# Query and key projections of five head pairs moved into the attention, and the first FFN weight loaded by casting loads

**Profile.** One profiled execution on the slowest core, in us unless ns is written; L12 is line 12 of the kernel. 1 busy time (PEld: TensorE's weight loads), 2 busy tenths in 40 slices (PEclk: granted clock), 3 DMA queues, 4 the chain that ended last, 5 costly groups with the idle time before them and its releaser, 6 DMA issues.

```text
span 4120.3 us, 59806 instructions; the slowest of 8 cores (4067.9 to 4120.3 us)
## 1 busy us (share of the span) xinstructions
PE 3427.3 (83%) x21152; PEld 1664.7 (40%) x21152; DVE 1896.4 (46%) x2692; ACT 1343.8 (33%) x1903; POOL 555.1 (13%) x460
## 2 busy tenths in 40 slices
PE   1767958873799999998969995887189999999998
PEld 0434534431344444444435553443034444444444
DVE  3434448774343434343324544877244444443442
ACT  0212356682122222221113334668122222222221
POOL 1764000003202353345000000000000000000000
PEclk7888976797999999999989997679599999999999
DMA  8786356547734767876334435444623443333322
GB/s 224 162 192 162 116 156 137 126 125 228 155 129 143 170 179 206 196 145 194 107 132 157 133 118 155 112 107 114 205 74 115 129 133 103 123 123 125 119 90 77
DMA packets 444657, 586.33 MB, mean 142 GB/s; under 512 B 119608, under 2 KB 377912, under 8 KB 437688
## 3 DMA queue, kind: packets, MB, share of 16 engines
q1 hardware_dynamic: 416048, 451.15, 36.5%
q0 software_dynamic: 19104, 97.78, 13.0%
q10 hardware_dynamic: 9216, 33.56, 2.0%
HBM read 544.09 MB, written 128.74 MB: 163 GB/s over the span
## 4 chain that ended last, share of the span: by engine, by line
PE 67%; DVE 10%; DMA 10%; issue 5%; ACT 5%; SPq 2%; DVEq 0%; another core or an unknown queue 0%; ACTq 0%
PE psall L865 29%; PE psall L879 14%; PE psall L689 6%; PE psall L838 5%; PE psall L699 3%; ACT ET L1017 3%; DMA xt<-x 2%; DVE acc L1338 2%; DMA adaw<-w_ada 2%; PE psall L731 2%; DVE PT L1316 1%; DVE PT L1309 1%; DMA Vd<-v_scr 1%; PE psall L764 1%; PE psall L680 1%
## 5 line engine op out<-in xcount | busy, mean ns | idle before, releaser
L865 PE MATMUL psall<-hT,wis 128*128 128x512 bf16 x5632 | 1259.8, 383 | 52.2 <-DMA wis<-wi_scr 32.6
L865 PEld LDWEIGHTS psall<-hT,wis 128*128 128x128 bf16 x5632 | 552.9, 99 | 725.6 <-issue 79.9
L879 PE MATMUL psall<-wosb,actb 128*128 128x512 bf16 x2816 | 637.6, 387 | 52.3 <-DVE actb L1439 46.9
L1439 DVE TENSOR_TENSOR actb<-psall,sil 128x512 bf16<-128x512 f32 x352 | 243.3, 691 | 937.1 <-ACT sil L1099 937.0
L1017 ACT ACTIVATE ET<-psall 128x1024 bf16<-128x1024 f32 (+3 forms) x528 | 497.6, 962 | 191.6 <-PE psall L731 119.1
L1099 ACT ACTIVATE sil<-psall 128x512 f32<-128x512 f32 x352 | 210.0, 597 | 1036.1 <-PE psall L865 1035.6
L879 PEld LDWEIGHTS psall<-wosb,actb 128*128 128x128 bf16 x2816 | 276.6, 99 | 397.4 <-issue 91.6
L689 PE MATMUL psall<-hT,winb 128*128 128x512 bf16 x1536 | 345.3, 387 | 42.6 <-ACT qst L981 36.8
L838 PE MATMUL psall<-wout_sb,mx 128*128 128x512 bf16 x1024 | 246.4, 384 | 45.4 <-DVE rsm L1391 40.2
L764 PE MATMUL psall<-PT,Vd 128*64 128x128 bf16 (+3 forms) x1536 | 202.3, 295 | 78.7 <-DVE acc L1338 37.1
L1309 DVE TENSOR_TENSOR PT<-ET,BA 128x1024 bf16<-128x1024 bf16 (+2 forms) x288 | 183.6, 637 | 136.3 <-ACT ET L1017 133.8
(11 more groups left out here) (119 smaller groups left out, 3309.4 us busy)
## 6 DMA issues: line engine op xcount, KB each, us to landing
wis<-wi_scr SPq DMA_DIRECT2D x160, 1024.0 KB, 8.0
qk_scr<-qst SPq DMA_DIRECT2D x192, 128.0 KB, 2.4
acc<-rec_scr SPq DMA_DIRECT2D x24, 1024.0 KB, 10.1
adaw<-w_ada POOLq DMA_DIRECT2D x96, 256.0 KB, 5.0
wi_scr<-w_ffn_in POOLq DMA_DIRECT2D x16, 1408.0 KB, 20.7
xt<-x SPq DMA_DIRECT2D x8, 2048.0 KB, 18.2
adaw<-w_ada POOLq DMA_DIRECT2D x32, 512.0 KB, 8.0
mx<-mix_scr SPq DMA_DIRECT2D x16, 1024.0 KB, 8.8
```

Source lines behind the costliest of these rows:

```text
L865: mm = e.matmul(pb[(j % 2) * 2 + gi], lhsT=wis[N % 2][:, gi, k, (j % 4) * 128:(j % 4) * 128 + 128], rhs=hT3[:, k, :], start=(k == 0), stop ...
L879: mm = e.matmul(pb[4 + g % 2], lhsT=actb[:, j, s * 128:(s + 1) * 128], rhs=wosb[:, j, nh * 512:(nh + 1) * 512], start=(j == 0), stop=(j == ...
L1439: e.tensor_tensor(out=actb[:, j, :], in0=pb[(j % 2) * 2 + 1], in1=sil[J % 2][:, :], op=ALU.mult).then_inc(s_act, 1)
```

**Old kernel.**

| | us |
|---|---|
| median of 3 runs | 4139.25 (4137.52 to 4587.27) |
| profiled execution, its own time | 4121.8 |
| its span, slowest core | 4120.3 |
| spans of the eight cores | 4067.9 to 4120.3 |
| granted clock of the eight cores | 0.907 to 0.916 |

**Reference program.**

```python
# S = 4096, D = 1024, 6 heads of 64 in mixer A, 6 in mixer C, d_ff = 2816, two layers
for l in range(2):
    mod = silu(c) @ w_ada[l] + b_ada[l]
    sh1, sc1, g1, sh2, sc2, g2 = split(mod, 6)
    h = rmsnorm(x, norm_mix[l]) * (1 + sc1) + sh1
    z = h @ w_in[l]                                   # 1024 -> 2560
    qa, ka, va, ub, qc, kc, vc = split(z)             # 384 x 3, 256, 384 x 3
    oa = rmsnorm(dilated_mixture_attention(qa, ka, va), norm_a_out[l])   # dilations 1, 4, 16
    ob = multiscale_pool(ub, w_pool[l], pool_scale[l])
    oc = rmsnorm(neighbourhood_attention(qc, kc, vc, rpb[l]), norm_c_out[l])
    x = x + g1 * (concat([oa, ob, oc]) @ w_out[l])
    h2 = rmsnorm(x, norm_ffn[l]) * (1 + sc2) + sh2
    gate, up = split(h2 @ w_ffn_in[l], 2)             # 1024 -> 2 x 2816
    x = x + g2 * ((silu(gate) * up) @ w_ffn_out[l])
return rmsnorm(x, norm_final)
```

**Patch.** The projection stage keeps the pooling block, both value blocks and the query and key block of the first pair. It also stores the modulated, transposed input (hT) to DRAM. During each of the first five pairs of the attention the next pair's queries and keys are projected: 16 units of eight matmuls, each into one PSUM bank, on hT tiles loaded again from DRAM (1 MB, two buffers) and with a weight slice of 256 columns from a casting load; ScalarE or VectorE writes the result into QT or KT. To make room the exponential and weight tiles go from four to three buffers, the neighbourhood sums from two pairs of banks to three banks in turn, and the normalised output from one whole row to two quarters. The output weight is written to DRAM and loaded again for the FFN stage. The DRAM casts of layer 0's w_ffn_in are gone: the first FFN tile gets it by casting loads straight into its weight buffers, and each buffer is then stored to DRAM for the seven other tiles.

```diff
-QK_COLS = (0, 128, 256, 384, 512, 640, 1408, 1536, 1664, 1792, 1920, 2048)
-Q_SCALE = (0.125, 0.125, 0.125, 1.0, 1.0, 1.0, 0.125, 0.125, 0.125, 1.0, 1.0, 1.0)
+
+Q_COL = (0, 128, 256, 1408, 1536, 1664)
+K_COL = (384, 512, 640, 1792, 1920, 2048)
+FIRST = ((0, 1152, 256), (256, 0, 128), (384, 384, 128), (512, 768, 384), (896, 2176, 384))
+FW = 1280
...
-    qk_scr = dscr("qk_scr", [12, 128, S_], BF16)
+    qk_scr = dscr("qk_scr", [2, 128, S_], BF16)
+    hT_scr = dscr("hT_scr", [8, 128, 8 * 512], BF16)
...
-    ET = [sb("ET%d" % i, [128, 2, 512], BF16) for i in range(4)]
-    PT = [sb("PT%d" % i, [128, 2, 512], BF16) for i in range(4)]
+    ET = [sb("ET%d" % i, [128, 2, 512], BF16) for i in range(3)]
+    PT = [sb("PT%d" % i, [128, 2, 512], BF16) for i in range(3)]
...
+    mixst = [sb("mixst%d" % i, [128, 1024], BF16) for i in range(2)]
+    hTr = [sb("hTr%d" % i, [128, 8, 512], BF16) for i in range(NHT)]
+    wq = [sb("wq%d" % i, [128, 8, 256], BF16) for i in range(2)]
...
+    UNIT_AT = ([{2 + u * 14 // 5: u for u in range(16)}, {2 + u * 7 // 3: u for u in range(16)}])
+    unit_on_act = []
+    for p in range(5):
+        for gi in sorted(UNIT_AT[p // 3]):
+            unit_on_act.append(gi >= 16 if p < 3 else UNIT_AT[1][gi] % 2 == 1)
...
-                e.wait_ge(s_winc, 16 * 8)
-                for part, (c0, c1) in enumerate(((0, 1408), (1408, PW))):
-                    e.dma_start(out=winb[:, :, c0:c1], in_=win_scr[:, c0:c1].rearrange("(k p) c -> p k c", p=128)).then_inc(s_win[1][part], 16)
+                e.wait_ge(s_winc, 16 * 5)
+                e.dma_start(out=winb[:, :, :], in_=win_scr.rearrange("(k p) c -> p k c", p=128)).then_inc(s_win[1], 16)
...
+                if tt + 2 < 8:
+                    load_x(tt + 2)
+                e.wait_ge(s_hT, 4 * (l * 8 + tt + 1))
+                e.dma_start(out=hT_scr[tt], in_=hTs[tt % 2][:, :, :].rearrange("p k n -> p (k n)")).then_inc(s_hst[tt % 2], 16)
...
-                for ci in range(12):
+                for ci in range(2):
...
+            def load_h(n):
+
+                N = l * 40 + n
+                if N >= NHT:
+                    e.wait_ge(s_qp, 2 * (N - NHT + 1))
+                e.dma_start(out=hTr[N % NHT][:, :, :], in_=hT_scr[n % 8].rearrange("p (k n) -> p k n", k=8)).then_inc(s_hr[N % NHT], 16)
...
+                if p < 5:
+                    for n in range(4, 7):
+                        load_h(p * 8 + n)
+                        if p == 0:
+                            load_rp(n - 2)
+                if p > 0:
+                    store_mix(p - 1, (0, 1))
+                if p < 3:
+                    e.wait_ge(s_pv, l * NG + PAIR_BASE[p] + 32)
+                    if p < 2:
+                        load_v(p + 1, 1)
+                    else:
+                        load_vc(1)
+                if p == 0:
+                    load_rp(5)
+                if p < 5:
+                    load_h(p * 8 + 7)
+                if p > 0:
+                    store_mix(p - 1, (2, 3))
+                if p < 4:
+                    load_h(p * 8 + 8)
+                    load_h(p * 8 + 9)
+                if p < 3:
+                    e.wait_ge(s_pv, l * NG + PAIR_BASE[p] + 48)
+                    if p < 2:
+                        load_v(p + 1, 2)
...
+            if l == 1:
+                e.wait_ge(s_wic, 16 * 8)
+                load_quad(0)
+                load_quad(1)
...
-                for q in range(2, 6):
-                    load_quad(tt * 6 + q)
+                if l == 0 and tt == 0:
+
+                    for q in range(6):
+                        e.wait_ge(s_wif[q % 2], 32 * (q // 2 + 1))
+                        w = 512 if q < 5 else 256
+                        for gi in range(2):
+                            e.dma_start(out=wi_scr[0][:, gi * DFF + q * 512:gi * DFF + q * 512 + w].rearrange("(k p) c -> p k c", p=128), in_=wis[q % 2][:, gi, :, 0:w]).then_inc(s_wis[q % 2], 16)
+                    for i in range(2):
+                        e.wait_ge(s_wis[i], 96)
+                else:
+                    for q in range(2, 6):
+                        load_quad(tt * 6 + q)
...
-                for ci in range(12):
-                    if tt == 0 and ci == 6:
-                        e.wait_ge(s_win[l][1], (128, 16)[l])
+                for ci in range(2):
                     bank_free(g)
                     for k in range(8):
-                        mm = e.matmul(pb[2 + g % 6], lhsT=winb[:, k, QK_COLS[ci]:QK_COLS[ci] + 128], rhs=hT[:, k, :], start=(k == 0), stop=(k == 7))
+                        mm = e.matmul(pb[2 + g % 6], lhsT=winb[:, k, 256 + ci * 128:384 + ci * 128], rhs=hT[:, k, :], start=(k == 0), stop=(k == 7))
                     mm.then_inc(s_p1, 1)
                     g += 1
...
+            def pair_step(p, u):
+
+                n = p * 16 + u
+                N = l * 40 + p * 8 + u // 2
+                if u == 0:
+                    e.wait_ge(s_wq[p % 2], 32 * ((0, 3)[l] if p % 2 == 0 else (0, 2)[l]) + 32 * (p // 2 + 1))
+                if u % 2 == 0:
+                    e.wait_ge(s_hr[N % NHT], 16 * (N // NHT + 1))
+                if n > 0:
+                    na, nd = unit_count(n - 1)
+                    if unit_on_act[n - 1]:
+                        e.wait_ge(s_qeA, l * unit_count(79)[0] + na)
+                    else:
+                        e.wait_ge(s_qeD, l * unit_count(79)[1] + nd)
+                c0 = (u % 2) * 128
+                for k in range(8):
+                    mm = e.matmul(pb[7], lhsT=wq[p % 2][:, k, c0:c0 + 128], rhs=hTr[N % NHT][:, k, :], start=(k == 0), stop=(k == 7))
+                mm.then_inc(s_qp, 1)
...
-                    bo, bd = pb[4 + 2 * (n % 2)], pb[5 + 2 * (n % 2)]
+                    if opens and n >= 1:
...
             for i in range(2, NG):
                 scores(i)
                 values(i - 2)
+                p, gi = pair_of(i)
+                if p < 5 and gi in UNIT_AT[p // 3]:
+                    pair_step(p, UNIT_AT[p // 3][gi])
...
+            def pair_evict(p, u):
+                n = p * 16 + u
+                if not unit_on_act[n]:
+                    return
+                e.wait_ge(s_qp, l * 80 + n + 1)
+                dst = (QT, KT)[u % 2][(p + 1) % 2]
+                e.activation(out=dst[:, (u // 2) * 512:(u // 2 + 1) * 512], in_=pb[7], func=AF.Copy, scale=(0.125, 1.0)[u % 2]).then_inc(s_qeA, 1)
...
-        for part, (c0, c1) in enumerate(((0, 1408), (1408, PW))):
-            for k in range(8):
-                e.dma_start(out=winb[:, k, c0:c1], in_=w_in[0, k * 128:(k + 1) * 128, c0:c1]).then_inc(s_win[0][part], 16)
+        for o, c, w in FIRST:
+            e.dma_start(out=winb[:, :, o:o + w], in_=w_in[0, :, c:c + w].rearrange("(k p) c -> p k c", p=128)).then_inc(s_win[0], 16)
...
-                if n % 4 == 3:
-
-                    r = n // 4
-                    e.dma_start(out=wi_scr[0, r * 128:(r + 1) * 128, :], in_=w_fi[0, r * 128:(r + 1) * 128, :]).then_inc(s_wic, 16)
...
+            def load_wq(p):
+
+                if p >= 2:
+                    e.wait_ge(s_qp, l * 80 + 16 * (p - 1))
+                for j, c in enumerate((Q_COL[p + 1], K_COL[p + 1])):
+                    e.dma_start(out=wq[p % 2][:, :, j * 128:(j + 1) * 128], in_=w_in[l, :, c:c + 128].rearrange("(k p) c -> p k c", p=128)).then_inc(s_wq[p % 2], 16)
...
+                for q in range(6):
+                    w = 512 if q < 5 else 256
+                    if q >= 2:
+                        e.wait_ge(s_fi, quad_done(q - 2))
+                        e.wait_ge(s_wis[q % 2], 32 * (q // 2))
+                    for gi in range(2):
+                        e.dma_start(out=wis[q % 2][:, gi, :, 0:w], in_=w_fi[0, :, gi * DFF + q * 512:gi * DFF + q * 512 + w].rearrange("(k p) c -> p k c", p=128)).then_inc(s_wif[q % 2], 16)
...
-                            for r in range(8):
-                                e.dma_start(out=win_scr[r * 128:(r + 1) * 128, :], in_=w_in[1, r * 128:(r + 1) * 128, :]).then_inc(s_winc, 16)
+                            for o, c, w in FIRST:
+                                e.dma_start(out=win_scr[:, o:o + w], in_=w_in[1, :, c:c + w]).then_inc(s_winc, 16)
```

More of the change, by code:

```diff
@@ L169, in pool_pieces @@
     return out
+NHT = 2
 def build_nc():
@@ L345, in build_nc, with unit_count @@
     MIX_ROW = (0, 1, 2, 5, 6, 7)
-    NP1 = 22 + 7 * 26 + 4
+    NP1 = 12 + 7 * 16 + 4
+    UNIT_AT = ([{2 + u * 14 // 5: u for u in range(16)}, {2 + u * 7 // 3: u for u in range(16)}])
[3 more added lines that the diff above has]
+            unit_on_act.append(gi >= 16 if p < 3 else UNIT_AT[1][gi] % 2 == 1)
+    def unit_count(n):
+        a = sum(unit_on_act[:n + 1])
+        return a, n + 1 - a
     def pair_of(i):
@@ L444, in sync_engine @@
             for tt in range(8):
-                for ci in range(12):
+                if tt + 2 < 8:
[3 more added lines that the diff above has]
+                for ci in range(2):
```

(64 more changed lines are left out.)

205 lines of the change are left out of this document (100 added, 105 removed).

**Estimate beforehand.** TensorE was taken to bound layer 1's projection, and TensorE, VectorE and ScalarE together the attention. Terms: -125 - 105 - 15 + 180 + 45 = -20 us, so 4119 us, between 3990 and 4240.

**Effect.** New time over old: 1.0476, so slower.

| | before | after |
|---|---|---|
| median, us | 4137.52 (3 runs, 4132.88 to 4139.25) | 4331.98 (4 runs, 4322.02 to 4347.20) |
| ratio to before, 95% interval | | 1.0476 (1.0435 to 1.0516) |
| profiled execution, its own time, us | 4121.8 | 4334.45 |
| its span, slowest core, us | 4120.3 | 4332.9 |

The change makes the kernel 4.8% slower.

A forecast was written before the change was run, and what follows sets the result against it.

The forecast's parts named there:

- That term of the sum: Both attentions: of 138 us of moved matmuls per layer, 48 us are hidden, so +90 us per layer, +180 us together.
- the burdens that the prediction names beside it: Attention: units between score groups, 16 evictions per pair, 40 reloads of 1 MB, one of four sum banks lost; no separate sizes.
- The hidden share: Attention of each layer: 48 of the 138 us of moved matmuls disappear into idle time and the low clock.
- The prediction's way to end slower: Attention clock near 0.75, late reloads, nothing hidden: +140 us per layer, a stalled tile +85 us, about 4260 us; slower 0.26.
- idle time and low clock as room: Attention: TensorE busy 130.38 of 160 us at clock 0.79, so moved matmuls find space; 48 us taken as hidden.
- Layer 1's projection: Projection of layer 1, limited by TensorE: gives back 125 us once query and key matmuls move out.
- Layer 0's: Projection of layer 0: loses matmuls and DRAM casts but stays tied to GpSimd, so it gives back 105 us.
- the smaller first weight: A separate gain of 15 us, counted beside the savings of the two projections.
- the reason given: Layer 0's first FFN tile: casting a 2048 KB quad takes some 30 us, more than its matmuls, on DMA 0.71 busy.
- The 45 us: Layer 0's first FFN tile: fetching float32 weights itself by casting loads costs +45 us.

**Why the prediction was wrong.**

The prediction was 4119 us, between 3990 and 4240, most likely no change; 4332 us were measured.

**The main cause, and the step that failed.** The change moved 138 us of projection matmuls per layer into the attention, as units of eight matmuls between the score groups. The prediction took 48 us of them as hidden in the attention's idle time and low clock, so that each attention should grow by 90 us. They grew by 205.1 and 185.1 us, 390 us together, while the two projections shrank by 256 us. That term of the sum is the step that failed: it counts matmul time only, and the burdens that the prediction names beside it (a sum bank less, the reloads, the copies, the units' place in the stream) have no price in it. Of the 390 us, 94 are the sum banks: with only the three banks in turn put into the kernel before, the attentions grew from 857 to 951 us. Another 208 us went when seven of eight matmuls and the reloads of the input were left out, and the kernel then ran in 4097.6 us. The last 88 us stayed even so.

The hidden share itself was not too high, as far as these runs show. Leaving out seven eighths of the matmuls, 242 us at the full clock, shortened the attentions by 104 us with the reloads and by 151 us without: 43 to 63% of their length, where the prediction counted 65% (90 of 138 us). Only in the sum did the attention hide nothing: apart from the banks it grew by 296 us for 276 us of matmuls.

The prediction's way to end slower was a clock near 0.75, late reloads and 140 us per attention. The clock rose instead, and each attention still grew by more than that; 47 us of it, on average, are the banks, which had no term there either.

**Why idle time was not room.** Before, TensorE was busy 298 of 429 us in layer 1's attention, ScalarE 278 and VectorE 305, and the prediction read idle time and low clock as room. But the three engines pass each score group round: scores, exponential, weights, values. Of TensorE's 130.5 idle us, 74 were waits for ScalarE and VectorE in that loop and 27 waits for the first loads. A unit runs where it stands in the program, ahead of the next scores, and then ScalarE and VectorE wait. With one of eight matmuls in each unit TensorE's idle time in layer 1's attention, apart from waits for reloads, was 145 us; with all eight it was 156 us. So the matmuls filled no idle time; what was hidden of them came from the clock, at which all other matmuls took 279 us in place of 326. ScalarE's longest waits in layer 1's attention without the first loads, 2540 to 2900 us, kernel before (engine, line, who ended the wait: us in total, times, longest):

```profile
ACT ET L1017 <- PE psall L731: 61.1, 69, 2.8
ACT ET L1017 <- PE psall L739: 22.1, 29, 2.7
```

Kernel after, 2560 to 3090 us:

```profile
ACT ET L1124 <- PE psall L820: 124.3, 67, 8.6
ACT ET L1124 <- PE psall L812: 106.5, 63, 6.3
```

ScalarE waited 83 us for scores before and 231 us after, 148 us more. With the three banks alone it waited 128 us, so 45 of the 148 us are the banks and some 103 us the units. One stretch of the timeline after the change, in the fourth pair, shows how both causes work (start us, us, engine, line, what, and the idle time before it with what ended it):

```profile
2893.44 3.19 PE L892 MATMUL psall<-hTr,wq 128*128 128x512 bf16 x7 [5.64 <-DMA hTr<-hT_scr]
2896.56 0.40 PE L820 MATMUL psall<-QT,KT 64*128 64x448 bf16 x4
...
2897.12 1.02 ACT L1124 ACTIVATE ET<-psall 128x1024 bf16<-128x1024 f32 x1 [8.60 <-PE psall L820]
...
2898.32 0.76 DVE L1434 TENSOR_TENSOR PT<-ET,EC 128x896 bf16<-128x896 bf16 x2 [8.93 <-ACT ET L1124]
...
2898.99 0.68 DVE L1462 TENSOR_SCALAR acc<-psall 128x512 f32<-128x512 f32 x1
...
2899.82 0.48 PE L869 MATMUL psall<-PT,Vd 128*64 128x512 bf16 x2 [2.20 <-DVE acc L1462]
```

A unit waits 5.64 us for its input, runs 3.19 us, and all that time the next scores stand behind it: ScalarE is idle 8.60 us and VectorE 8.93. Then the values of the next block wait 2.20 us for VectorE's copy of the sums, which itself came late.

**The bank that was given up.** The prediction named the lost sum bank among the burdens but gave it no price of its own. It is worth 13.5 to 18.9 us in each neighbourhood pair of 45 to 48 us. With two pairs of banks the copy of one block's sums runs beside the next block; with three in turn TensorE waits for it at every block, 17.0 us in eight waits in the last pair. Waits for weighted scores of 10.5 us go to 0.7 in exchange, and the granted clock falls from 0.99 to 0.76 there, with TensorE busy 44.4 us in place of 33.2 for the same matmuls. The Trainium skill, "Perfetto Trace Analysis", section "Optimization Strategy", says that the same gap repeating on an engine that should be saturated can mean too few SBUF or PSUM buffers for the next tile; this case agrees, with a gap of about 2 us at each block that appears when the three banks in turn are put alone into the kernel before. Three exponential and weight buffers in place of four, put into the kernel before alone, cost nothing: the ratio of the times was 1.0004 (0.9969 to 1.0038).

**The clock.** The prediction counted TensorE's low clock in the attention as part of the room. The clock did rise with the added matmuls, from 0.78 to 0.87 of full in layer 1, between the levels of 1.2 and 2.4 GHz, and it fell to 0.69 when seven of eight matmuls were left out. It was not enough: the other matmuls of that stage became 19 us shorter (298.5 to 279.3), and TensorE's idle time became 47 us longer (130.5 to 177.8).

**The reloads.** The units' input is loaded again from DRAM, 40 loads of 1 MB per layer. The prediction named these reloads as a burden without a price. Left out alone they are worth 57 us in both attentions, 104 us when the matmuls are cut to one of eight as well.

**What was right.** Layer 1's projection was to give back 125 us and gave 127.2. Layer 0's was to give 105 us, and the smaller first weight 15; together the stage gave 128.5, of which 44 us are the DRAM casts of the first FFN weight: with these put back the stage took 44 us more.

**The first FFN tile.** The casting loads were to cost 45 us in layer 0's first FFN tile; the stage grew by 63.3 us, but not for the reason given. The first tile reached its output matmuls 10.7 us later than before (185.0 against 174.3 us after the start of the stage). In it TensorE waited for the casting loads no longer than for the loads from DRAM before (21.2 against 21.1 us); new was a wait of 14.3 us for the output weight. The second and third tile lost 33 us each: casts of the next layer's weights, now at other moments, came just before the weight loads that TensorE waited for. With that part of the change undone the FFN stage took 59 us less and the projection 44 us more, and the ratio to before stayed at 1.0443 (1.0390 to 1.0495). The 45 us were a size near the truth by luck. The Trainium skill, "DMA: Bandwidth & Descriptors", section "Issuing engines are not separate DMA queues", says that transfers started by different engines run on the same 16 DMA engines and interleave; the trace agrees, with TensorE's longest wait for a weight load at 32.0 us right behind such a cast, while the casting queue held 82.0% of the DMA engines' time; such a load lands in 7.9 us in the median.

**Open.** Layer 1's FFN grew by 14.6 us, for which the sum had no term; 10.0 us of it are TensorE's wait at its start for the output weight, which the change loads again. Of the 88 us that remain with one matmul in each unit and without reloads, 31 us are longer first waits for data at the start of the two attentions; one matmul of each unit, the copies and the units' place in the stream were not told apart. The normalised output in two quarters was not tried alone.

**What to carry to other kernels.**

Idle time of an engine that takes its turn in a loop with others need not be a reserve: before moving work into it, ask what ended those waits, and whether the moved work would stand ahead of the work that the other engines wait for. Price each burden that a change brings (a bank, a buffer, a reload) as a term of its own, by the waits that it creates at each turn and by what they do to the clock; here the bank cost 94 us, the reloads 57 to 104 us and the buffers nothing. The moment at which a transfer on the side starts can decide whether it meets a load that matters, so a part that looks neutral can move a stall from one tile to another.

**What the runs showed of the hardware that was not expected.**

Leaving out seven eighths of the moved matmuls, 242 us at the full clock over both layers, shortened the attentions by only 104 us. In layer 1 the granted clock fell with them from 0.87 to 0.69, and all other matmuls there took 326 us in place of 279; the waits for reloads grew by 22 us as well. In this stage, work that kept TensorE busy was partly paid for by the clock, and its removal partly eaten by it, so the price of a matmul there could not be read from its duration.

The bank taken from the neighbourhood sums cost more by the clock than by waiting. In layer 1's attention, with the three banks in turn alone, TensorE's idle time grew by 13 us (130.5 to 143.4) and its busy time for the same 3192 matmuls by 28 us (298.5 to 326.6), the granted clock falling from 0.78 to 0.73.
